# Routing each tile of 128 tokens in two halves of 64 tokens

### Which function is being tuned?

```python
q = (hc @ w_query).reshape(PEER_CHUNK, PEER_HEADS, 2, D_KEY // 2)
s = jnp.einsum('chpd,hpnd->chpn', q, sub_keys).astype(jnp.float32)
s_top, i_top = lax.top_k(s, PEER_TOPK)
cand = (s_top[:, :, 0, :, None] + s_top[:, :, 1, None, :]).reshape(PEER_CHUNK, PEER_HEADS, PEER_TOPK * PEER_TOPK)
cand_id = (i_top[:, :, 0, :, None] * N_KEYS + i_top[:, :, 1, None, :]).reshape(PEER_CHUNK, PEER_HEADS, PEER_TOPK * PEER_TOPK)
best, pos = lax.top_k(cand, PEER_TOPK)
eid = jnp.take_along_axis(cand_id, pos, axis=-1)
gate = jax.nn.softmax(best, axis=-1).astype(hc.dtype)
u = jnp.take(u_tab, eid, axis=0)
act = jax.nn.gelu(jnp.einsum('chkd,cd->chk', u, hc)) * gate
v = jnp.take(v_tab, eid, axis=0)
return jnp.einsum('chk,chkd->cd', act, v)
```

### What does the change do?

A tile is routed in two halves of 64 tokens, r = 0 and 1. The partitions of a routing operation hold 64 tokens twice: the lower 64 partitions two heads of each group of four, the upper 64 the other two. The score products write quarters of 64 x 128 accordingly. The searches are as many and as large as before in all; the elementwise operations are twice as many, each half as wide. `idxT` and `gateT` are written per half, and the gathers and the visits wait for a half. The first half is routed where the whole tile was; the second half of the even tile follows after `hidden`, with visits between its steps, ahead of the scores of the odd tile. In c0 the modulation pieces and the work of the first block are put to other steps.

```diff
-STEPS = ["residue", "parts", "top 0", "top 1", "top 2", "top 3", "pairs 0", "pairs 1", "pairs 2", "pairs 3",
-         "keys 0", "keys 1", "keys 2", "keys 3", "experts"]
+STEPS = ["top 0", "top 1", "pairs 0", "pairs 1", "keys 0", "keys 1", "keys 2", "keys 3"]
+HALF = P // 2
...
-                   "n2": [13], "queried": [14, 15], "pairs 0": [16], "pairs 2": [17]}
-        ADDED_AT = {**MODS_AT, "queried": [], "pairs 0": [], "top 1": [14], "top 3": [15], "pairs 2": [16], "keys 1": [17]}
+                   "n2": [13], "queried": [14, 15], "pairs 0": [16], "pairs 1": [17]}
+        ADDED_AT = {**MODS_AT, "queried": [], "top 0": [14], "top 1": [15], "pairs 0": [], "pairs 1": [16], "keys 3": [17]}
...
-                while owed[0] >= PACE and seen[0] < min(segment[1], PAIRS * ready[0]):
+                while owed[0] >= PACE and seen[0] < min(segment[1], PAIRS // 2 * ready[0]):
...
-                for hh in range(4):
-                    h = 4 * a + hh
-                    for p in range(2):
-                        last = mm(o[p][:, hh * P:(hh + 1) * P], qp[64 * p:64 * p + 64, h, in_h(n)],
-                                  keys[64 * p:64 * p + 64, h, :], start=True, stop=True)
-                        if hh == 3:
-                            full(last, ("sc", n, a, p))
+                for i in range(4):
+                    for b in range(2):
+                        h, at = 4 * a + 2 * b + i % 2, n % 2 * P + i // 2 * HALF
+                        for p in range(2):
+                            last = mm(o[p][HALF * b:HALF * b + HALF, i * P:(i + 1) * P], qp[64 * p:64 * p + 64, h, at:at + HALF],
+                                      keys[64 * p:64 * p + 64, h, :], start=True, stop=True)
+                            if (i, b) == (3, 1):
+                                full(last, ("sc", n, a, p))
...
+            def routes(n, r, beside={}):
+
+                for step in STEPS:
+                    what = step.split()[0]
+                    beat((step, n, r), {"top": 4.4, "pairs": 3.2, "keys": 2.0}[what] if n < 2 else {"top": 12.4, "pairs": 7.6, "keys": 4.6}[what])
+                    if (n, r) == (0, 0):
+                        mods_at("c0", step)
+                    for piece in beside.get(step, ()):
                         piece()
                 pe.wait_ge(sem("routed"), nxt("routed"))
-                o = bank(("ij", n))
-                pe.transpose(o[:, 0:P], eid, ident[:, :])
-                full(pe.transpose(o[:, P:2 * P], gat.rearrange("p a b -> p (a b)"), ident[:, :]), ("ij", n))
-                ready[0] = n + 1
-                ready_at[n] = seen[0]
+                o, f = bank(("ij", n, r)), slice(HALF * r, HALF * r + HALF)
+                for b in range(2):
+                    q = slice(HALF * b, HALF * b + HALF)
+                    mm(o[q, 0:HALF], eid[q, f], ident[q, q], start=True, stop=True)
+                    last = mm(o[q, HALF:P], gat.rearrange("p a b -> p (a b)")[q, f], ident[q, q], start=True, stop=True)
+                full(last, ("ij", n, r))
+                ready[0] = 2 * n + r + 1
+                ready_at[2 * n + r] = seen[0]
...
+                rows_by_pair(n - 1, [0])
+                routes(n - 1, 1, {"top 0": [lambda: rows_by_pair(n - 1, range(1, 8))]})
                 for a in range(2):
-                    rows_by_pair(n - 1, [a])
                     scores(n, a)
                 if tag == "x0":
                     stream("tile 1 done", max(seen[0], 2 * PAIRS + 2))
-                routes(n, {"top 0": [lambda: rows_by_pair(n - 1, range(2, 8))], **beside})
+                for r in range(2):
+                    routes(n, r, beside.get(r, {}))
...
-            BESIDE = {"top 1": [lambda: hidden(1, bank)], "top 2": [lambda: norm("f", "n1"), lambda: rows_after(1)],
-                      "top 3": [lambda: first_products(0)], "pairs 2": [lambda: first_products(1)]}
+            BESIDE = {0: {"top 1": [lambda: hidden(1, bank)], "pairs 1": [lambda: norm("f", "n1"), lambda: rows_after(1)],
+                          "keys 1": [lambda: first_products(0)]}, 1: {"top 0": [lambda: first_products(1)]}}
...
-                    sp.wait_ge(sem("idx_ready"), 2)
+                    sp.wait_ge(sem("idx_ready"), 4)
...
+            def hidden(n):
+
+                for a in range(2):
+                    dve.wait_ge(sem("part1"), 2 * n + a + 1)
+                    p = full_bank(dve, ("ht", n, a))
+                    link(dve.tensor_tensor(out=hres[:, a * 512:(a + 1) * 512], in0=p, in1=hp1[:, a * 512:(a + 1) * 512], op=SUB))
+                    dve.sem_inc(free(("ht", n, a)), 1)
+                dve.sem_inc(sem("residue"), 1)
+                dve.wait_ge(sem("part2"), n + 1)
+                dve.tensor_tensor(out=hp3, in0=hres, in1=hp2, op=SUB).then_inc(sem("parts_ready"), 1)
+                dve.wait_ge(sem("parts_ready"), n + 1)
+
+            def route(n, r, step):
+
+                what, e = step.split()[0], int(step.split()[-1])
+                hh, f = slice(4 * r, 4 * r + 4), slice(HALF * r, HALF * r + HALF)
+                if what == "top":
+
+                    dve.wait_ge(sem("scores_ready"), 4 * n + 2 * e + 2)
+                    sixteen_best(top, tix, sc, [(i, i) for i in range(8 * r + 4 * e, 8 * r + 4 * e + 4)])
+                    if e == 1:
+                        dve.tensor_copy(tixb[:, 8 * r:8 * r + 8, :], tix[:, 8 * r:8 * r + 8, :]).then_inc(sem("ranked"), 1)
...
+                        link(dve.scalar_tensor_tensor(out=eid[:, f], in0=ij[:, 0, hh, :].rearrange("p a b -> p (a b)"), scalar=float(NKEY),
+                                                      in1=ij[:, 1, hh, :].rearrange("p a b -> p (a b)"), op0=MUL, op1=ADD))
...
+            def experts(n, r):
+
+                f = slice(HALF * r, HALF * r + HALF)
+                p = full_bank(dve, ("ij", n, r))
+                if n >= 2:
+
+                    dve.wait_ge(sem("outputs"), PAIRS * (n - 1))
+                dve.tensor_scalar(out=idxT[:, n % 2, f], in0=p[:, 0:HALF], scalar1=float(n // 4 * NEXP), scalar2=None, op0=ADD)
+                link(dve.tensor_copy(gateT[:, n % 2, f], p[:, HALF:P]))
+                dve.sem_inc(free(("ij", n, r)), 1)
+                dve.sem_inc(sem("idx_ready"), 1)
+
+            def routes(n, r, beside={}):
+
+                for step in STEPS:
+                    route(n, r, step)
+                    beat(step, n, r)
+                    if (n, r) == (0, 0):
                         mods_at("c0", step)
                     for piece in beside.get(step, ()):
                         piece()
-                route(n, "experts")
+                experts(n, r)
...
+                routes(n, 0)
                 hidden(n)
 
             def route_second(tag, beside={}):
 
                 n = TILE_OF[tag] + 1
+                routes(n - 1, 1)
                 for a in range(2):
                     beat("sc", n, a)
                 if tag == "x0":
                     beat("tile 1 done")
-                routes(n, 2, beside)
+                for r in range(2):
+                    routes(n, r, beside.get(r, {}))
...
+                    link(A_(s4[:, :, 2 * a:2 * a + 2, q, :], p.rearrange("p (r h k) -> p r h k", r=2, h=2)))
...
+                        act.wait_ge(sem("ranked"), 2 * n + r + 1)
+                        i = slice(8 * r, 8 * r + 8)
+                        A_(tixe[:, i, :, :], tixb[:, i, :].unsqueeze(3).to_broadcast([P, 8, TOPK, TOPK])).then_inc(sem("ranks_spread"), 1)
...
 
-                if 2 * g % P == 0:
-                    pool.wait_ge(sem("idx_ready"), 2 * g // P + 1)
+                if 2 * g % HALF == 0:
+                    pool.wait_ge(sem("idx_ready"), 2 * g // HALF + 1)
                 for tok in (2 * g, 2 * g + 1):
                     j = tok % SLOTS
...
                     for ahead in range(asked, min(g + 3, g1)):
-                        n = ahead // PAIRS
-                        if ahead > g and ahead % PAIRS < 2 and ready_at[n] > PAIRS * n - 2:
+                        m = ahead // (PAIRS // 2)
+                        if ahead > g and ahead % (PAIRS // 2) < 2 and ready_at[m] > PAIRS // 2 * m - 2:
```

More of the change, by code:

```diff
@@ L857, in route_first @@
                 hidden(n, hold)
-                routes(n)
+                routes(n, 0)
                 for a in range(2):
@@ L1406, in _ @@
             t4 = top.rearrange("p (h q) k -> p h q k", q=2)
-            all4 = [P, PH, TOPK, TOPK]
+            all4 = [P, 4, TOPK, TOPK]
             def sixteen_best(value, index, data, these):
@@ L1425, in sixteen_best, with keys_by_rank @@
                 link(last)
-            def keys_by_rank(a):
-                link(dve.tensor_tensor(out=eqp, in0=posb[:, a, :, :].unsqueeze(2).to_broadcast(all4),
+            def keys_by_rank(a, hh):
+                part = eqp[:, hh, :, :]
+                link(dve.tensor_tensor(out=part, in0=posb[:, a, hh, :].unsqueeze(2).to_broadcast(all4),
```

(109 more changed lines are left out.)

### What did one profiled run look like?

The page is one execution under the profiler, slowest core; times in us unless marked ns, Lnnn a source line. Parts: engine busy times, 40 slices in busy tenths (PEclk is TensorE's granted clock), DMA queues, the critical chain, the costliest instruction groups (busy, mean ns, idle before and its releaser), DMA issues.

```text
span 3317.3 us, 36982 instructions
## 1 busy us (share of the span) xinstructions
PE 2336.2 (70%) x12540; PEld 1281.0 (39%) x12540; DVE 1679.4 (51%) x4368; ACT 558.5 (17%) x1179; POOL 1480.8 (45%) x1577
## 2 busy tenths in 40 slices
PE   7899867898999888995465444447898545444444
PEld 5477624365777545764121000004587400000000
DVE  2521576644233586436965444443712795444444
ACT  2320231401100235102240000002511210000000
POOL 1100044444444444430666777771000167777775
PEclk9999978799999898997575555557899755555555
DMA  8967679899999896991999999993233299999998
GB/s 307 352 209 267 238 269 350 304 354 378 362 365 366 323 347 235 363 334 64 375 349 388 409 409 409 409 409 111 70 114 134 84 379 409 409 409 406 409 409 341
DMA packets 325915, 1047.22 MB, mean 316 GB/s; under 512 B 27424, under 2 KB 38752, under 8 KB 325728
## 3 DMA queue, kind: packets, MB, share of 16 engines
q0 software_dynamic: 240192, 880.90, 69.2%
q1 hardware_dynamic: 85536, 163.95, 14.1%
HBM read 1043.70 MB, written 1.05 MB: 315 GB/s over the span
## 4 chain that ended last, share of the span: by engine, by line
PE 49%; DVE 18%; issue 13%; DMA 10%; ACT 3%; PEld 3%; POOL 2%; PEldq 0%; DVEq 0%; ACTq 0%; POOLq 0%
PE ps L404 24%; PE ps L440 12%; DVE UV L1044 8%; DMA UV<-in_v_tab,idxT 7%; PE ps L426 4%; PEld ps L404 3%; ACT arena L1679 2%; PE ps L396 2%; DMA W<-in_w_mod 2%; POOL UV L2157 1%; PE ps L529 1%; PE ps L571 1%; DVE arena L1415 1%; DVE arena L1424 1%; DVE arena L1418 1%
## 5 line engine op out<-in xcount | busy, mean ns | idle before, releaser
L1044 DVE SCALAR_TENSOR_TENSOR UV<-ps,UV 128x1024 f32<-128x1024 f32 x768 | 909.8, 1222 | 833.4 <-PE ps L426 816.3
L2157 POOL DMA_INDIRECT UV<-in_u_tab,idxT x768 | 723.5, 942 | 1182.4 <-DVEq L1510 498.1
L440 PE MATMUL ps<-UV,acts 128*32 128x512 f32 x3072 | 632.5, 908 | 560.3 <-DVE acts L1053 456.6
L2167 POOL DMA_INDIRECT UV<-in_v_tab,idxT x768 | 724.9, 944 | 281.6 <-issue 198.8
L404 PE MATMUL ps<-H,W 128*128 128x256 f32 (+2 forms) x3296 | 668.7, 363 | 36.4 <-ACT H L1679 26.5
L404 PEld LDWEIGHTS ps<-H,W 128*128 128x128 f32 (+1 forms) x3296 | 574.7, 194 | 147.3 <-issue 76.6
L404 PE MATMUL ps<-arena,W 128*128 128x256 f32 (+1 forms) x1632 | 371.6, 385 | 20.4 <-issue 8.6
L440 PEld LDWEIGHTS ps<-UV,acts 128*32 128x32 f32 x3072 | 78.3, 129 | 716.1 <-DVE acts L1053 572.7
L404 PEld LDWEIGHTS ps<-arena,W 128*128 128x128 f32 (+1 forms) x1632 | 304.4, 190 | 103.3 <-issue 53.2
L426 PE MATMUL ps<-hs,selb 32*128 32x512 bf16 x1536 | 208.5, 530 | 153.1 <-DVE UV L1044 153.0
L1679 ACT ACTIVATE gel<-dots 128x2 f32<-128x2 f32 x384 | 77.4, 202 | 1255.9 <-DVE UV L1044 1247.3
(11 more groups left out here) (198 smaller groups left out, 1698.9 us busy)
## 6 DMA issues: line engine op xcount, KB each, us to landing
W<-in_w_in SPq DMA_DIRECT2D x30, 2048.0 KB, 10.1
UV<-in_w_mod POOLq DMA_DIRECT2D x18, 2048.0 KB, 12.3
W<-in_w_ff SPq DMA_DIRECT2D x16, 2048.0 KB, 14.2
UV<-in_w_ada POOLq DMA_DIRECT2D x9, 2048.0 KB, 11.7
W<-in_w_out SPq DMA_DIRECT2D x8, 2048.0 KB, 11.4
W<-in_w_mod POOLq DMA_DIRECT2D x6, 2048.0 KB, 19.9
W<-in_w_query SPq DMA_DIRECT2D x6, 2048.0 KB, 9.2
UV<-in_u_tab,idxT POOLq DMA_INDIRECT x768, 8.8
```

Of the source, the lines that this page charges most:

```text
L440: last = mm(ps[q:q + GROUP, YB, :], acts[:, tok % SLOTS, GROUP - 1 - r:2 * GROUP - 1 - r], Vs[:, tok % SLOTS, hf * 512:(hf + 1) * 512], st ...
L1044: dve.scalar_tensor_tensor(out=Us[:, j, :], in0=ps[:, b:b + 2, :].rearrange("p a b -> p (a b)"), scalar=1.0, in1=Us[:, j, :], op0=MUL, op1 ...
L2157: pool.indirect_dma_start(Us[:, j, :], None, A["u_tab"], off).then_inc(sem(f"u_arrived{j}"), 16)
L2167: pool.indirect_dma_start(Vs[:, j, :], None, A["v_tab"], off).then_inc(sem(f"v_arrived{j}"), 16)
```

### How fast was the old version?

| quantity | value |
|---|---|
| median of three executions | 3320.21 us (3319.95 to 3325.86) |
| span of the profiled execution | 3317.3 us |
| TensorE matmul busy | 2336.2 us (70%) |
| VectorE busy | 1679.4 us (51%) |
| GpSimd busy | 1480.8 us (45%) |
| gather queue (software_dynamic) | 880.90 MB, 69.2% of 16 engines' span |
| the chain that ended last | PE 49%, DVE 18%, issue 13%, DMA 10% |

### Did it help?

The edit cost 0.9% of the run time.

The changed kernel takes 3353.21 us, the median of four executions (3348.63 to 3357.42), against 3320.34 us: a ratio of 1.009 with a 95% interval of 1.0076 to 1.0105, 33 us slower by the medians. The forecast was 17 us faster.

The account below looks back on a forecast made before the run. DMA was taken to bound x0 and x1 once gathers run, TensorE what follows c0. 15 us earlier less 2.5, twice, gives 25; less 8 in c0 leaves 17 us, so 3303 us, range 3287 to 3318.

Parts of the forecast that it names:

- The early start in the later tiles: In x0 and x1, gathers wait for a whole tile's routing; they would start about 15 us earlier in each.
- The forecast's sum for a half: Routing half of tile 4 takes 24 of 48.5 us, plus some 9 for later scores, rank spread and fixed costs.
- What the moved half costs between the visits: In x0 and x1, 50 us more of shared VectorE at 389 instead of 410 GB/s cost 2.5 us per segment.
- The step that failed: In c0, VectorE works almost without a break between the `experts` of tiles 0 and 1; net loss 8 us.
- the extra half tile: In c0, half a tile more of routing lies between the `experts` of tiles 0 and 1: 22 us.
- an earlier start: In c0, the earlier start returns some 5 us, since the modulation weights also gate it.
- TensorE work spared later: After c0, visits done early spare TensorE later; no separate size given.
- Four more visits: In c0, perhaps four more visits fall between the `experts` of tiles 0 and 1; no separate size given.
- The way to the other side: c0 passes its 22 us and extra visits on in full, about 30 against 20 gained: 3330 us; slower had 0.09.

### Why was the prediction wrong?

The main cause of the slowdown is c0, the first two tiles: from the expert numbers of tile 0 to those of tile 1, VectorE's routing, visits and waits took 175.4 us instead of 122.3, and the block that follows started that much later. With c0 put back entirely, its order and its other pieces included, and the halves kept in the four later tiles, the kernel took 3307.5 us, 0.48% under the kernel before; with the halves in c0 too it is 0.90% over. The halves in c0, with the pieces that moved for them, cost about 46 us (1.38% of 3320), those in the later tiles gain about 16.

**The early start in the later tiles was right.** The forecast gave 15 us for each of the two places where gathers stand still until a tile is routed. Measured: 14.7 us twice, the first expert numbers coming 33.8 instead of 48.5 us after the first search. The forecast's sum for a half, 24 us plus some 9 for later scores, the spread of the ranks and the narrower operations, held in its size and in its reasons: a half is not half of a routing. With both halves routed before any gather, a tile took 60.6 us instead of 48.5: 6.5 us are waits of the first half for scores and for ScalarE's copy of the ranks, and about 5 are VectorE's own time for operations that are twice as many (50.2 us busy against 45.3). An elementwise comparison took 1.22 us on 2,048 bf16 elements and 0.69 on 1,024. The Trainium skill, "VectorE: DVE Perf Modes", in its section on the TRN2 errata, says that VectorE operations that read SBUF run slower than the specification by a fixed cost per instruction, not by a factor. The trace shows a fixed part, 0.16 us by these two durations (an estimate, 2 x 0.69 - 1.22); how much of it is above a specification no run here shows.

**What the moved half costs between the visits was mis-sized in the first place and about right in the second.** The forecast gave 2.5 us back in each segment. Between the first expert numbers of x0 (tiles 2 and 3) and the routing of x1 (tiles 4 and 5) it was 12.4 us, after the first expert numbers of x1 2.2. With c0 put back the two were 9.1 and 1.0. In x0, routing between the visits now lasts from about 1600 to 1760 us, where it had lasted from 1566 to 1672; these some 50 us more were foreseen. The rate was not: the forecast took 389 GB/s for it, against 410 without routing, and measured are 316 to 390, 356 in the mean, with VectorE busy for 15.6 to 18.9 of every 20 us. An estimate from these windows: 160 us at 356 GB/s lose 21 us of gathering, the 106 us before at 380 lost 8, and the difference is near the 12.4.

**The step that failed is c0.** The forecast read VectorE as working almost without a break from the expert numbers of tile 0 to those of tile 1, put 22 us for the extra half tile into that stretch, took 5 off for an earlier start and more for TensorE work spared later, and came to a net loss of 8 us. Measured is a net 44.6 us: the stretch grew by 53.1 us (122.3 to 175.4), the start came 3.3 us earlier, and 5.2 came back later. VectorE had been busy for 95.4 of the 122.3 us, and its idle time grew with its work. Three terms make the 53:

- Routing on VectorE: 30 us, not 22 (51.2 to 81.5 us busy in the lines of the routing, the hidden rows and `experts`). Half a tile more is some 25 us of it, and tile 1 in halves costs 5 more than whole.
- Four more visits (20 pairs instead of 16): 10 us of VectorE. The forecast named them but gave them no price of their own.
- Waiting: 13 us more, mainly for the spread rows that TensorE makes (28.9 us against 15.1). The forecast had no term for it.

Neither DMA nor TensorE filled the stretch, so little of this could hide: it moved 269 GB/s, against 409 where the gathers run alone, and TensorE was busy for 95.9 of 175.5 us; in one piece it was busy for 3.1 of 20 us and in another for 5.4, with a granted clock of 0.59 and 0.50, the second being the lower of its two levels, 1.2 GHz. The block that follows is limited by TensorE: it was busy for 19.7 of every 20 us from 560 to 600 us before, and the same begins at 600 us in the changed kernel. And the gain that pays for the half in the later tiles is missing in c0: VectorE stands still for 14.0 us for modulation products and for 10.4 us for ScalarE while it routes the first half (6.3 us in all for the whole tile before), and the modulation vectors come last there (it adds the last of them at 426.3 us and writes the expert numbers at 426.6), so the first gather moved from 431.5 to 428.0 us only.

How the c0 loss divides was tried as well. With both halves of tile 0 routed before the stream, the change lost 20 us of its excess (3332.9 us); with the later tiles in the old order too, the same step was worth 18 us (3403.7 against 3385.2). So the place of that half is a little under half of the loss. What remains with both halves of tile 0 ahead of the stream: tile 0 takes 12.1 us longer to route (72.0 against 59.9 from its first search), and the stretch of tile 1 is still 140.7 us, with 5 us more of routing and 13 more of idle time than before.

That idle time is not the price of the halves alone. The first products of the block that follows stand in TensorE's order between the visits of the stretch, in four groups of 32 matmuls, 7.2 us each, and the change put them beside other steps of the routing. Behind a group VectorE waits for the spread rows of the next visit: 5.9 to 6.4 us where it had only visits to do meanwhile, at most 2.9 where it had 4.5 us or more of other work. Over the four groups that makes 10.7 us before, 21.0 in the change, 18.1 with tile 0 whole. With the products one group of steps later the change waited 11.2 us there, its stretch was 7 us shorter and the kernel took 3343.4 us (an interval that overlaps that of the change); with tile 0 whole the later steps left the wait at 19.2 us and the kernel at 3330.7 us against 3332.9. So, by these waits and the medians, some 10 us of the c0 loss belong to the place of the products and not to the halves.

The way to the other side that the forecast named was the right one, c0 passing its half tile and the visits on in full: 30 us and 3330 us. It was still too small, for want of the narrow operations and the waiting. It had also got too little weight: the trace before showed TensorE-bound work behind c0, and nothing in it said that 22 us more of VectorE would be absorbed.

### What carries over to other kernels?

Splitting a serial stage so that a consumer may start on half of it paid here only where the consumer stood idle and limited what followed. Ask it of every place where the stage occurs: the same split brought 14.7 us at each of two, of which 12.4 and 2.2 were given back, and cost 44.6 at a third. The second half has to be paid for in the middle of the consumer's work: count its time, the extra work dealt out beside it and the waits that it moves. Where two engines work through their own fixed orders, a long group on one (7.2 us of matmuls here) needs about as much other work beside it on the engine that waits for what stands behind the group. The first half takes more than half: 33.8 of 48.5 us here, by the fixed part of each operation and by inputs that it now needs earlier.

### What was not expected of the hardware?

A quarter of the elements took half the time on VectorE: the sums of ranks took 0.42 us on 512 bf16 elements, 0.29 on 256 and 0.22 on 128. With the 0.69 us on 1,024 and 1.22 on 2,048 these lie on one line, an estimate from the five durations: 0.16 us for each operation and 0.53 us for every 1,024 elements. Halving all elementwise operations of a tile's routing, with the searches unchanged in number and size, cost 5 us of VectorE on about 51 (51.2 to 56.1 us busy).
